# Recurrent chunks split in other steps, a table product ahead of the maxima, and the rotation issued by GpSimd

## The diff under test

Step numbers of the recurrent splits change. The last tile's product with the sine table is placed before the maxima of step 23, with its sum left behind them. The four rotation transfers of each tile are issued by GpSimd in a loop of its own, each tile's after the sum of the tile before, and no longer by ScalarE.

```diff
--- before.py
+++ after.py
@@ -367,7 +367,7 @@
         head_sums = bank(6)[:, 2 * P:2 * P + TT * HEADS]
 
 
-        lru_mix = [22, 24, 26, 28]
+        lru_mix = [22, 23, 28, 30]
         head_mix = [29, 31]
 
 
@@ -536,6 +536,14 @@
             nc.gpsimd.tensor_scalar(spl[:, 1, :], acc, -LRU_C, None, ALU.mult).then_inc(spl_ready, 1)
             pool.wait_ge(gates_done, 2 * LC)
             pool.dma_start(cos_t[:, :, :], rope).then_inc(rope_loaded, 16)
+            for n in range(N_QK):
+                pool.wait_ge(q_copied, 2 * n + 2)
+                if n:
+                    pool.wait_ge(qk_ready, n)
+                for m in range(2):
+                    a, b = 64 * m, 64 * m + 32
+                    pool.dma_start(q_rot[a:a + 32, :], q_sb[b:b + 32, n % 2, :]).then_inc(rot_loaded, 16)
+                    pool.dma_start(q_rot[b:b + 32, :], q_sb[a:a + 32, n % 2, :]).then_inc(rot_loaded, 16)
             for c in range(LC):
                 pool.wait_ge(mix_hi, c + 1)
                 nc.gpsimd.tensor_tensor(xl[:, LC + c, :], gel[:, c, :], xh[:, LC + c, :].bitcast(F32),
@@ -1165,12 +1173,6 @@
                 act.activation(q_sb[:, n % 2, cols_], unit_bank(u), ACT.Copy,
                                scale=Q_SCALE if n % 2 == 0 else 1.0).then_inc(q_copied, 1)
                 if hf == 1:
-                    act.wait_ge(q_copied, u + 1)
-                    act.wait_ge(qk_ready, n)
-                    for m in range(2):
-                        a, b = 64 * m, 64 * m + 32
-                        act.dma_start(q_rot[a:a + 32, :], q_sb[b:b + 32, n % 2, :]).then_inc(rot_loaded, 16)
-                        act.dma_start(q_rot[b:b + 32, :], q_sb[a:a + 32, n % 2, :]).then_inc(rot_loaded, 16)
                     hi_early(P_QK + n + 2)
 
             for u in range(EARLY):
@@ -1634,6 +1636,8 @@
 
             def rope_sin(n):
                 dve.tensor_tensor(q_rot[:, :], q_rot[:, :], cos_t[:, 1, :], ALU.mult).then_inc(rope_step, 1)
+
+            def rope_sum(n):
                 dve.wait_ge(rope_step, 2 * n + 2)
                 dve.tensor_tensor(qk(n), q_sb[:, n % 2, :], q_rot[:, :], ALU.add).then_inc(qk_ready, 1)
 
@@ -1641,6 +1645,7 @@
                 lo_early(P_QK + n + 2)
                 rope_cos(n)
                 rope_sin(n)
+                rope_sum(n)
 
             dve.wait_ge(spl_ready, 1)
 
@@ -1714,6 +1719,8 @@
                     max_step(s)
                 if 1 <= s <= steps:
                     combine_step(s - 1)
+                if s == unit_end(UNITS - 1) + 2:
+                    rope_sin(N_QK - 1)
                 if s < steps and not max_first:
                     max_step(s)
                 for n in range(2, N_QK):
@@ -1722,7 +1729,9 @@
                     if s == unit_end(2 * n + 1) + 1:
                         rope_cos(n)
                     if s == unit_end(2 * n + 1) + 2:
-                        rope_sin(n)
+                        if n < N_QK - 1:
+                            rope_sin(n)
+                        rope_sum(n)
                 early_norm(s)
 
             lo_early(P_OUT + 2)
```

## The program it belongs to

```python
def apply_rope(t, pos):
    half = t.shape[-1] // 2
    ...
    t1, t2 = tf[..., :half], tf[..., half:]
    out = jnp.concatenate([t1 * cos - t2 * sin, t2 * cos + t1 * sin], axis=-1)

def diff_attn_group(q, k, v, ...):
    q = apply_rope(q.reshape(B, T, ATT_HEADS, 2, ATT_HEAD_DIM), pos)
    k = apply_rope(k.reshape(B, T, ATT_HEADS, 2, ATT_HEAD_DIM), pos)
    ...
    def one_block(args):                       # 128 queries of all heads
        s = jnp.einsum("bqhmd,bkhmd->bhmqk", qblk, k).astype(f32) * scale
        s = jnp.where(causal, s, jnp.float32(-1e30))
        p = jax.nn.softmax(s, axis=-1)
        w = p[:, :, 0] - lam * p[:, :, 1]
        return jnp.einsum("bhqk,bkhe->bqhe", w.astype(v.dtype), v)

# in reference():
y_lru = rglru_group(...)                       # 512 features
y_att = diff_attn_group(...)                   # 512 features
mixed = jnp.concatenate([y_lru, y_att], axis=-1)
x = x + rms_norm(jnp.einsum("bte,ed->btd", mixed, w_out[l]), norm_mix_post[l])
```

## Baseline

| what | value |
|---|---|
| median of 3 runs | 1168.44 us (1167.63 to 1168.49) |
| the profiled execution: its time, its span | 1167.39 us, 1165.6 us |
| TensorE matmul busy | 1131.1 us (97%) |
| VectorE busy | 768.4 us (66%) |
| ScalarE busy | 406.8 us (35%) |
| GpSimd busy | 36.6 us (3%) |
| mean granted TensorE clock | 0.99 of full speed |

### Profiler output for the unedited kernel

The page is one execution under the profiler, slowest core; times in us unless marked ns, Lnnn a source line. Parts: engine busy times, 40 slices in busy tenths (PEclk is TensorE's granted clock), DMA queues, the critical chain, the costliest instruction groups (busy, mean ns, idle before and its releaser), DMA issues.

```text
span 1165.6 us, 13983 instructions
## 1 busy us (share of the span) xinstructions
PE 1131.1 (97%) x5119; PEld 914.2 (78%) x5119; DVE 768.4 (66%) x1099; ACT 406.8 (35%) x732; POOL 36.6 (3%) x62
## 2 busy tenths in 40 slices
PE   7999999999989999999989999999999999999996
PEld 6888887777656788878868888888888888888885
DVE  6666765755677546773567667667666766766768
ACT  7433923545566327644212212112212221211222
POOL 0300000000020110000000000000000000000010
PEclk9999999999989999999989999999999999999999
DMA  6111323111100455121112011011110111101152
GB/s 228 53 37 46 135 85 87 46 37 37 37 19 19 151 192 198 57 73 37 37 37 73 37 41 66 36 72 36 38 70 36 72 36 57 50 36 72 37 227 116
DMA packets 23399, 83.14 MB, mean 71 GB/s; under 512 B 3088, under 2 KB 3216, under 8 KB 23232
## 3 DMA queue, kind: packets, MB, share of 16 engines
q1 hardware_dynamic: 17424, 62.92, 15.3%
q0 software_dynamic: 4112, 15.40, 3.5%
q10 hardware_dynamic: 1824, 4.29, 1.6%
HBM read 70.02 MB, written 8.39 MB: 67 GB/s over the span
## 4 chain that ended last, share of the span: by engine, by line
PE 88%; DVE 7%; ACT 2%; DMA 1%; issue 1%; ACTq 0%; SPq 0%; DVEq 0%
PE pair L352 26%; PE pair L354 26%; PE pair L353 26%; PE pair L717 3%; PE pair L752 2%; DMA raw<-weights 1%; PE pair L734 1%; PE pair L720 1%; DVE y_gain L2080 1%; PE pair L566 1%; DVE yacc L2065 1%; DVE wl L1485 1%; DVE h_sb L2094 1%; DVE negmax L1661 1%; DVE diag L1682 0%
## 5 line engine op out<-in xcount | busy, mean ns | idle before, releaser
L352 PE MATMUL pair<-wdh,xh 128*128 128x512 f32 x480 | 187.1, 390 | 0.6 <-DVE yacc L1882 0.6
L353 PE MATMUL pair<-wdl,xh 128*128 128x512 f32 x480 | 186.9, 389 | 0.0
L354 PE MATMUL pair<-wdh,xl 128*128 128x512 f32 x480 | 186.9, 389 | 0.0
L1882 DVE TENSOR_TENSOR yacc<-yacc,pair 128x1024 f32<-128x1024 f32 x104 | 126.9, 1221 | 78.1 <-PE pair L354 78.1
L352 PEld LDWEIGHTS pair<-wdh,xh 128*128 128x128 f32 x480 | 90.1, 188 | 20.1 <-DVE yacc L1882 1.0
L354 PEld LDWEIGHTS pair<-wdh,xl 128*128 128x128 f32 x480 | 90.1, 188 | 18.7
L353 PEld LDWEIGHTS pair<-wdl,xh 128*128 128x128 f32 x480 | 90.1, 188 | 18.6
L352 PE MATMUL pair<-xh,wh 128*128 128x512 f32 x256 | 102.3, 400 | 1.0 <-DVE xl L1508 1.0
L1373 ACT ACTIVATE up_h<-raw 128x384 fp32r<-128x384 f32 x52 | 25.5, 513 | 219.6 <-DMA raw<-weights 219.6
L354 PE MATMUL pair<-xh,wl 128*128 128x512 f32 x256 | 100.0, 391 | 0.0
L353 PE MATMUL pair<-xl,wh 128*128 128x512 f32 x256 | 99.8, 390 | 0.0
(11 more groups left out here) (302 smaller groups left out, 2101.7 us busy)
## 6 DMA issues: line engine op xcount, KB each, us to landing
raw<-weights SPq DMA_DIRECT2D x76, 512.0 KB, 3.4
wd_f<-weights SPq DMA_DIRECT2D x26, 512.0 KB, 3.6
x_sb<-x SPq DMA_DIRECT2D x8, 512.0 KB, 7.6
q_rot<-q_sb ACTq DMA_DIRECT2D x32, 128.0 KB, 2.4
out<-h_sb POOLq DMA_DIRECT2D x8, 512.0 KB, 3.6
h_sb<-out POOLq DMA_DIRECT2D x8, 512.0 KB, 10.2
out<-h_sb SPq DMA_DIRECT2D x7, 512.0 KB, 2.6
x_a<-x POOLq DMA_DIRECT2D x4, 512.0 KB, 6.3
```

The costliest lines, as they stand in the source:

```text
L352: pe.matmul(o, a_hi, b_hi, start=first, stop=False)
L353: pe.matmul(o, a_hi, b_lo, start=False, stop=False)
L354: return pe.matmul(o, a_lo, b_hi, start=False, stop=last)
L1882: dve.tensor_tensor(y, y, pair[2 + t % 2][:, :], ALU.add).then_inc(y_added, 1)
```

## On the chip

The kernel needs nearly the same time, 0.43% less.

The change made the kernel faster: 1163.82 us median of 7 runs (1161.57 to 1165.33) against 1168.44 us of 7 runs (1167.14 to 1169.82), a ratio of 0.9957 with a 95% interval of 0.9946 to 0.9968, or 4.6 us.

The account below looks back on a forecast made before the run. TensorE was taken to bound attention while units are projected, then waits pass to VectorE and ScalarE. Gains of 0.3 + 0.6 against losses of 1.0 + 1.0 + 0.1 gave about 1 us slower: 1169.3 us, range 1166.3 to 1172.3.

Parts of the forecast that it names:

- the recurrent copies stay off the path: Recurrent splits at their new steps: ScalarE waits there anyway, GpSimd's last low part ends as the output projection begins; 0 to 0.2 us.
- Four transfer issues off ScalarE are worth about nothing: Each tile's four rotation issues, about 0.6 us each, leave ScalarE: worth nothing in the stretch bound by TensorE.
- 0.3 us for step 23's scores: Step 22: piece copy starts 2.4 us earlier, but exponentials also wait for the first maximum; step 23's scores gain about 0.3 us.
- The later rotation costs about 1 us before the first scores and 1 us in step 22: GpSimd's transfers land the rotation 1.0 to 1.5 us later, losing about 1 us at each of the two places.
- The table product fills the 0.7 us ahead of the maxima, for about 0.6 us: Step 23: last keys' table product moves into VectorE's 0.7 us before the maxima; sum ends near 326.5, gaining about 0.6 us.
- The strongest way to the other side: GpSimd's transfers land as quickly as ScalarE's and shorter waits around step 23 keep TensorE's clock up: 1165 us; faster, chance 0.20.

## Looking back

### Why the prediction was wrong

The forecast was 1169.3 us, within 1166.3 to 1172.3, with no measurable change as the likeliest; measured were 1163.82 us against 1168.44.

**The step that failed: "the recurrent copies stay off the path".** The forecast priced moving the recurrent splits from steps 22, 24, 26, 28 to 22, 23, 28, 30 at 0 to 0.2 us, because ScalarE was waiting anyway and because GpSimd's last subtraction, 2.35 us, would end in time for the output projection. It put VectorE's part at nothing: it never asked what VectorE does while GpSimd subtracts. In the kernel before, two of GpSimd's subtractions held VectorE up, by 2.14 us and 1.60 us, at places where VectorE sets the pace. That is the main cause of the whole outcome: with the step numbers changed alone the kernel took 1164.07 us (ratio 0.9958), and with everything but the step numbers 1168.75 us (ratio 0.9998).

**How the step numbers act.** In the kernel before, GpSimd's subtraction in step 24 ran from 337.37 to 339.71 us, and the first of VectorE's eight diagonal products (the 128x128 identity times a column of norm factors), recorded from 337.36, took 2.43 us; the eight together took 3.80 us in place of 1.66. GpSimd's subtraction in step 26 began at 347.79, and VectorE's subtraction for a weight piece, from 348.40, took 2.82 us for 1.22. At both places VectorE sets the next step: its maxima of the next step's scores come behind. With the new step numbers GpSimd subtracts elsewhere. From the start of one step's maxima to the next, in the profiled executions:

| kernel | steps 25 to 26 | 26 to 27 | 27 to 28 | 25 to 31 |
|---|---|---|---|---|
| before | 6.64 us | 6.11 us | 5.71 us | 33.41 us |
| after | 5.03 | 6.13 | 4.10 | 30.21 |
| step numbers alone | 5.03 | 6.11 | 4.11 | 30.20 |
| before, GpSimd held back | 5.03 | 6.12 | 4.10 | 30.20 |
| after with the old step numbers | 7.18 | 6.90 | 5.94 | 34.97 |
| before, rotation by GpSimd | 7.18 | 6.76 | 5.95 | 34.83 |

The three kernels without these two held places agree to within 0.02 us in each column. The three with them take 3.2 to 4.8 us longer, and the traces show why they differ from each other. From step 25 to 26 the whole hold of the diagonal products (2.14 us) counts in the last two. In the kernel before, the maxima of step 25 came late (they had waited 3.75 us for their scores, at a granted clock of 0.59 in 330 to 335 us), so the diagonal products began 2.91 us behind them and not 3.46, and only 1.6 us is left. From step 26 to 27, TensorE had waited 3.0 us for the held diagonal products (0.8 us where they weren't held). Behind that wait, in 345 to 350 us, the clock was 0.78 and 0.75 in the last two kernels, their eight products with the values took 3.17 and 3.02 us against 2.11 in the kernel before, and the maxima waited 0.70 and 0.57 us for their scores. In the kernel before, the slower stretch (0.66 in 340 to 345 us) fell on TensorE's product with the diagonals, 2.08 us for 1.13, and no maxima waited for it. The rows of the changed kernel with the old step numbers:

```profile
341.97 1.13 PE L781 MATMUL pair<-diag,ones 128*128 128x512 f32 x2 [3.00 <-DVE diag L1687]
...
344.20 3.17 PE L760 MATMUL pair<-wt,v_t 128*128 128x256 f32 x8
```

So the hold costs its own length and sometimes a slower stretch of TensorE behind it.

The kernel in which only GpSimd was made to wait until it ran beside maxima (1164.60 us, ratio 0.9964) shows the same 30.20 us, with ScalarE's copies where they had been. So it is GpSimd's time of work that counts, not ScalarE's; that ScalarE's copies cost nothing, the forecast had right.

In these traces VectorE and GpSimd take turns and don't share: of two such instructions that meet, the later one waits for the end of the earlier, whichever engine it is on. In after, GpSimd's first subtraction met VectorE's table product and took 2.93 us for 2.35. Maxima of scores in PSUM were never slowed: two of 768 columns took 1.82 us beside GpSimd and 1.82 us in step 21, without it. The Trainium skill says this in "SBUF — State Buffer", section "Who interferes with whom": the shared port pair of VectorE and GpSimd is an exclusive lock, taken by a VectorE instruction with two SBUF inputs against a GpSimd instruction that reads SBUF, and by `tensor_scalar` in a mode that uses both ports, while an instruction with at most one SBUF input outside those modes doesn't contend. The rows here agree: 3.80, 2.82 and 1.21 us held, the maxima not; which mode the diagonal products (`tensor_scalar`) ran in, no trace names. By that rule the two held places could have been found in the rows of before alone.

**"Four transfer issues off ScalarE are worth about nothing": right in the total, not in the parts.** With the rotation moved to GpSimd alone the kernel took 1169.20 us, ratio 1.0005 (0.9995 to 1.0014). In the profiled executions that is a loss early and a gain late. The maxima of step 2 began at 197.3 to 197.5 us in the three kernels whose ScalarE issues the rotation, and at 197.8, 199.2 and 199.3 us in the three with GpSimd. From the maxima of step 22 to those of step 25 the first three took 17.96, 17.88 and 19.12 us, the others 14.89, 16.53 and 16.87 us. The forecast's 0.3 us for step 23's scores is seen (their wait for the exponentials fell from 1.13 to 0.87 us). But in two of the three kernels with ScalarE one of its issues there took 1.25 and 1.31 us in place of 0.61, the wait was 1.8 us, and the clock in 320 to 325 us was 0.59 and 0.66. How much of this is the freed time and how much the clock wasn't separated.

**"The later rotation costs about 1 us before the first scores and 1 us in step 22": too large in its terms.** GpSimd's issues took 0.49 us each, where the forecast took 0.70 to 0.74 from others (its eight 512 KB stores, in the same trace, were issued in 0.54 us each), and the rotation landed in 2.7 us against 2.4, not 1.0 to 1.5 us later. The wait before the first scores grew from 1.2 to 1.6 us in the changed kernel. In step 22 nothing was lost: with the rotation alone moved, step 22's maxima to step 24's took 12.00 us against 12.25 before (14.6 and 14.4 us in the two kernels with the long ScalarE issue). What the forecast missed is that the longer wait can be followed by a slower stretch: in two of the three profiled kernels with this rotation the clock was 0.79 in 192 to 200 us, and these are the two in which the maxima of step 2 began after 199 us.

**"The table product fills the 0.7 us ahead of the maxima, for about 0.6 us": right in the trace, not resolved in the time.** With the old step numbers and the rotation by GpSimd in both kernels, the earlier table product cut the wait of step 24's scores for the sum from 2.33 to 1.72 us, and steps 22 to 24 took 11.61 us against 12.00. The times were 1168.75 and 1169.20 us, which isn't resolved.

**The strongest way to the other side, quick transfers and a clock that no longer sags, for 1165 us, came near the measured time by another cause.** The changed kernel with the old step numbers has GpSimd's transfers and the shorter wait, and took 1168.75 us. The kernel with the step numbers alone had a clock of 0.54 in 320 to 330 us and 0.96 in 330 to 345 us and was as fast as the changed one, at 1164.07 us. The profiled execution of after had no sag in 320 to 345 us, and there the step from the maxima of 24 to those of 25 took 3.24 us against 5.71; with the 3.2 us of steps 25 to 31 that makes up nearly all of its 5.8 us shorter span. It is the fastest of its seven runs and not the typical one.

**What stays open.** From step 25 to 31 the hold costs 3.2 us in the profiled execution of before and 4.8 and 4.6 us in the two other kernels with the old step numbers; the medians differ by 4.6 us. In the profiled executions of before and of the step numbers alone, the 3.2 us make up nearly the whole difference of the spans (1165.6 and 1162.3 us), and that execution of before (1167.39 us) was 1.1 us faster than the median of the kernel's 21 runs. Only profiled executions show the steps, so how often the slower stretch of TensorE comes behind the hold isn't known.

### What to carry to other kernels

Before calling a GpSimd instruction free because GpSimd is idle, lay its whole duration over VectorE's list: a VectorE instruction with two SBUF inputs, or one like the diagonal products here (`tensor_scalar` from SBUF to SBUF), that would start inside it waits until its end, as in these traces. Put such GpSimd work beside long VectorE instructions that read PSUM, such as the maxima here, or where VectorE waits anyway. A VectorE row whose mean is far above that of its twins in the same kernel (3.80 against 1.65 us) is the sign to look for.

### What the runs showed of the hardware

- A tiny instruction is held as long as a large one: a 128x1 blend of 0.22 us took 1.21 us, until GpSimd's 128x1024 subtraction ended. The reciprocal of 128x1 ahead of it, with one input, took its usual 0.16 us with GpSimd already 0.95 us into its work.
- GpSimd issued a 128 KB transfer between parts of SBUF in 0.49 us, ScalarE the same one mostly in 0.61 us, but in 1.25 and 1.31 us once each in two of three profiled kernels; from issue to landing they took 2.7 and 2.4 us.
- Waits of TensorE of 1.4 and 1.64 us behind full use were followed by a granted clock of 0.79 in 192 to 200 us in two profiled kernels (in one of them about 3.4 us at 0.63 us per 512-column product in place of 0.39), and a wait of 1.6 us in a third by none.
- Waits of TensorE of 3.0 us for the held diagonal products were followed by a granted clock of 0.78 and 0.75 in 345 to 350 us in two profiled kernels.
